# Four output-projection weight slots loaded earlier, key splits held back, and key evacuations reordered in a hybrid decoder layer

**Trace summary.** The page is one execution under the profiler, slowest core; times in us unless marked ns, Lnnn a source line. Parts: engine busy times, 40 slices in busy tenths (PEclk is TensorE's granted clock), DMA queues, the critical chain, the costliest instruction groups (busy, mean ns, idle before and its releaser), DMA issues.

```text
span 379.9 us, 6213 instructions; the slowest of 8 cores (376.1 to 379.9 us)
## 1 busy us (share of the span) xinstructions
PE 363.1 (96%) x2402; PEld 313.5 (83%) x2402; DVE 243.5 (64%) x423; ACT 211.3 (56%) x343; POOL 90.8 (24%) x73
## 2 busy tenths in 40 slices
PE   5999999997999998999989999999999999999993
PEld 4766877775778898899889899799989888889982
DVE  3991497899994999423152311434569888887584
ACT  4990758699799666503004020425458676766554
POOL 3068000004010000970007776592330000000000
PEclk9799999999999999999999999999999999999998
DMA  7991650416044617300899999907999999999301
GB/s 178 332 319 58 220 170 16 152 55 222 0 142 136 221 57 223 112 2 2 274 273 336 343 342 337 296 16 237 278 302 348 313 328 326 334 338 324 142 0 55
DMA packets 22476, 77.50 MB, mean 204 GB/s; under 512 B 2672, under 2 KB 3504, under 8 KB 22320
## 3 DMA queue, kind: packets, MB, share of 16 engines
q1 hardware_dynamic: 21296, 73.70, 59.9%
q10 hardware_dynamic: 1152, 3.41, 2.7%
HBM read 76.58 MB, written 0.52 MB: 203 GB/s over the span
## 4 chain that ended last, share of the span: by engine, by line
PE 68%; DVE 18%; ACT 5%; DMA 4%; issue 2%; POOL 1%; SPq 0%; DVEq 0%; ACTq 0%
PE ps L581 18%; PE ps L1047 8%; PE ps L667 6%; PE ps L946 6%; PE ps L1084 6%; PE ps L797 5%; PE ps L591 4%; DVE w_lo L1412 3%; PE ps L915 3%; DMA raw_gla<-wstream 2%; DVE lru_xc L1512 2%; DMA raw_own<-wstream 1%; DVE lru_ix L1535 1%; PE ps L628 1%; PE ps L1010 1%
## 5 line engine op out<-in xcount | busy, mean ns | idle before, releaser
L507 POOL TENSOR_SCALAR w_hi<-raw_own 128x1024 fp32r<-128x1024 f32 x12 | 15.8, 1318 | 110.7 <-DMA raw_own<-wstream 52.8
L1412 DVE TENSOR_TENSOR w_lo<-raw_own,w_hi 128x1024 fp32r<-128x1024 f32 x28 | 33.7, 1218 | 0.7 <-ACT w_hi L1126 0.7
L1126 ACT ACTIVATE w_hi<-raw_own 128x1024 fp32r<-128x1024 f32 x24 | 25.1, 1049 | 5.0 <-PE ps L1047 2.1
L512 POOL TENSOR_TENSOR w_lo<-raw_gla,w_hi 128x1024 fp32r<-128x1024 f32 x11 | 26.0, 2363 | 0.9
L581 PEld LDWEIGHTS ps<-ht,raw_h 128*128 128x128 f32 x208 | 24.6, 190 | 0.6
L581 PE MATMUL ps<-ht,raw_h 128*128 128x130 f32 x208 | 24.9, 274 | 0.0
L507 POOL TENSOR_SCALAR w_hi<-raw_gla 128x1024 fp32r<-128x1024 f32 x11 | 11.5, 1048 | 50.0 <-DMA raw_gla<-wstream 37.2
L591 PE MATMUL ps<-a_hi,w_hi 128*128 128x512 f32 x64 | 21.0, 409 | 0.0
L581 PEld LDWEIGHTS ps<-h_own,raw_own 128*128 128x128 f32 x160 | 18.5, 190 | 2.8 <-issue 2.8
L1318 ACT ACTIVATE ht<-x,par 128x130 f32<-128x130 f32 x16 | 6.5, 403 | 24.7 <-DVE x L1731 24.7
L591 PE MATMUL ps<-a_lo,w_hi 128*128 128x512 f32 x64 | 19.8, 391 | 0.0
(11 more groups left out here) (288 smaller groups left out, 1003.6 us busy)
## 6 DMA issues: line engine op xcount, KB each, us to landing
raw_own<-wstream SPq DMA_DIRECT2D x53, 512.0 KB, 7.5
raw_gla<-wstream SPq DMA_DIRECT2D x39, 512.0 KB, 9.2
raw_h<-wstream SPq DMA_DIRECT2D x28, 512.0 KB, 7.1
x<-xT SPq DMA_DIRECT2D x7, 512.0 KB, 10.7
raw_own<-xtok SPq DMA_DIRECT2D x7, 512.0 KB, 6.4
raw_h<-wstream ACTq DMA_DIRECT2D x4, 512.0 KB, 7.4
mem_raw<-memT SPq DMA_DIRECT2D x1, 1024.0 KB, 6.1
x<-xown SPq DMA_DIRECT2D x1, 520.0 KB, 7.3
```

Of the source, the lines that this page charges most:

```text
L507: pool.tensor_scalar(w_hi[:, i % SPLIT, :], raw(n)[:, :], 1.0, 1.0, ALU.mult, ALU.mult).then_inc(s_hi["pool"], 1)
L512: pool.tensor_tensor(w_lo[:, SPLIT_AT[n] % SPLIT, :], raw(n)[:, :], w_hi[:, SPLIT_AT[n] % SPLIT, :].bitcast(F32), ALU.subtract).then_inc(s ...
L1126: act.activation(w_hi[:, i % SPLIT, :], raw(n)[:, :], ACT.Identity).then_inc(s_hi["act"], 1)
L1412: dve.tensor_tensor(w_lo[:, i % SPLIT, :], raw(n)[:, :], w_hi[:, i % SPLIT, :].bitcast(F32), ALU.subtract).then_inc(s_lo["dve"], 1)
```

**Starting point.**

| what | value |
| --- | --- |
| time, median of 3 runs | 381.61 us (381.07 to 411.39) |
| time of the profiled execution | 381.89 us |
| its span on the slowest core (core 2) | 379.9 us |
| spans of the 8 cores | 376.1 to 379.9 us |
| TensorE busy | 363.1 us, 96% of the span |
| VectorE busy | 243.5 us, 64% |
| ScalarE busy | 211.3 us, 56% |
| GpSimd busy | 90.8 us, 24% |
| DMA | 77.50 MB, 204 GB/s over the span |
| DMA, 160 to 180 us | 2 GB/s |
| DMA, 180 to 190 and 190 to 200 us | 261 and 275 GB/s |
| DMA, 220 to 240 us | 328 GB/s |

**Reference program.**

```python
h = rmsnorm(x, g_mix); u = h @ w_in
q, k, v, og, gk_lr, xr, xg = split(u)
glog = log_sigmoid(gk_lr @ w_gk + b_gk) / 16
o = gla(q, k, v, glog)                      # chunked gated linear attention, 4 heads
y_gla = rmsnorm_per_head(o) * g_gla_head * silu(og)
hr = rglru(causal_conv4(xr), ...)           # a_t * h_(t-1) + b_t, a scan over 1024 steps
y_lru = hr * gelu(xg)
x = x + concat(y_gla, y_lru) @ w_mix_out    # the "mix" slots
xq = rmsnorm(x) @ w_xq
xk, xv = split(rmsnorm(mem) @ w_xkv)        # 256 memory tokens; the "xk" and "xv" slots
x = x + softmax(xq @ xk.T / 16) @ xv @ w_xo
gate, up = split(rmsnorm(x) @ w_ffn_in)
x = x + (silu(causal_conv3(gate)) * up) @ w_ffn_out
return rmsnorm(x) * g_final
```

**Patch.** The "gla" places are cut from six to two, and four places named "early" are made at the same address range: `mix` slots 0 to 3 go there. The first two wait for the last read of `kk` (`s_vt` 3 and `s_kq` 2), the other two for the third recurrence's copy (`s_y` 3), in place of waiting for the value weights' last use. GpSimd waits for the second scan (`s_scan` 2) before it makes its first key split. On VectorE the two reciprocals and `key(0)`, `key(1)` go ahead of the seven `lev` differences, and `key(5)` and the rest of `xt` 2 change places with others. ScalarE rounds `xt` 2 to 4 after `kd_hi` instead of around it.

```diff
-RAW_PLACES = {"own": 5, "h": 4, "gla": 6}
+RAW_PLACES = {"own": 5, "h": 4, "early": 4, "gla": 2}
...
-        return n >= {"own": 0, "h": SLOT["mix", 0], "gla": SLOT["mix", 5]}[kind]
+        return n >= {"own": 0, "h": SLOT["mix", 0], "early": SLOT["mix", 0], "gla": SLOT["mix", 5]}[kind]
...
-        raw_at = {"own": RAW, "h": A_HI + 16 * KIB, "gla": R2}
+        raw_at = {"own": RAW, "h": A_HI + 16 * KIB, "early": R2, "gla": R2 + 16 * KIB}
...
+                elif place[0] == "early":
+
+                    if place[1] < 2:
+                        sp.wait_ge(s_vt, 3)
+                        sp.wait_ge(s_kq, 2)
+                    else:
+                        sp.wait_ge(s_y, 3)
...
             for n in SPLIT_SLOTS[2:]:
+                if n == SLOT["xk", 0]:
+
+                    pool.wait_ge(s_scan, 2)
...
             round_weights("xt", 1)
-            round_weights("xt", 2)
 
             act.wait_ge(s_y, LRU_TILES)
-            round_weights("xt", 3)
             for c in range(PRE):
                 act.wait_ge(s_kt, c // 2 + 1)
                 act.activation(kd_hi[:, c, :], ps[:, 4 + c // 2, c % 2 * 2 * P:(c % 2 + 1) * 2 * P], ACT.Identity,
                                scale=srec[:, c:c + 1]).then_inc(s_khi, 1)
 
-            round_weights("xt", 4)
+            for c in range(2, 5):
+                round_weights("xt", c)
...
+            dve.wait_ge(s_mstd, 2)
+            dve.reciprocal(m_rstd[:, :], m_rstd[:, :]).then_inc(s_mrec, 1)
+            dve.reciprocal(m_rec[:, :], m_rec[:, :]).then_inc(s_mrec, 1)
+            dve.wait_ge(s_mrec, 2)
+            for i in range(2):
+                key(i)
+
             dve.wait_ge(s_ex_in, 3)
             own_b = bsum[:, :, :].rearrange("p j i -> p (j i)")
             for L, m in enumerate(LEVELS):
...
             ins.then_inc(s_ex_in, 1)
 
-            dve.wait_ge(s_mstd, 2)
-            dve.reciprocal(m_rstd[:, :], m_rstd[:, :]).then_inc(s_mrec, 1)
-            dve.reciprocal(m_rec[:, :], m_rec[:, :]).then_inc(s_mrec, 1)
-            dve.wait_ge(s_mrec, 2)
-            for i in range(4):
+            for i in range(2, 4):
                 key(i)
             rest_weights("xk", 5)
             rest_weights("xt", 0)
...
             rest_weights("xt", 1)
-            rest_weights("xt", 2)
...
+            key(5)
+            rest_weights("xt", 2)
             rest_weights("xt", 3)
-            key(5)
             dve.wait_ge(s_ex, 5)
```

**Predicted.** TensorE, busy 96% of the span, was taken to bound the kernel; gains of 1.7 + 0.7 + 0.9 = 3.3 us, less a few tenths in case another core sets the end, gave 378.5 us, from 376.6 to 381.3.

**After the run.** Change in run time: -0.38%.

The changed kernel takes 380.1 us (median of 9 runs, 379.65 to 380.69); the kernel before takes 381.47 us beside it (median of 9). The ratio is 0.9962 with a 95% interval of 0.9951 to 0.9972, so the change gains 1.4 us: it is real, and less than half of the 3.0 us forecast.

A forecast was written before the change was run, and what follows sets the result against it.

The forecast's parts named there:

- the projection's wait: Output projection: waits 1.7 us for a gla slot issued at the read-out; four slots moved earlier remove it whole.
- the stream of slots starts no later than before, so the gain should reach the end: Behind the projection: TensorE is busy nearly all the time, so the gain of 3.3 us, less a few tenths, reaches the end.
- The hold: Second recurrence's scan: 3.02 us beside GpSimd's key splits against 2.29; holding GpSimd gains 0.7 of 1.3 us at gate logits.
- The key order: Key-by-x products: key(5) comes about 1 us earlier without two w_lo ahead, gaining 0.9 of the 1.0 us wait.
- The path to the other side: Key-by-x products: later exponentials push kd_hi and kd_lo past their start, and the mix slots' wait stays; about 382.5 us.

**Why the prediction was right and wrong.**

**The main cause.** The gain of 1.4 us (381.5 to 380.1 us) comes from the hold of GpSimd and the new order of the key evacuations and splits, and not from the early places. Two stretches became shorter. From the start of the first recurrence's scan to the gate logits the kernel before took 22.6 us (22.7 on one core) and the changed one 21.9 us on all eight cores, and the wait before the gate logits fell from 1.3 to 0.5 or 0.6 us. Between the gate logits and the read-out seven of eight cores became 1.0 to 1.1 us shorter (90.5 to 89.4 us). With the places taken out of the changed kernel the first stretch was still 21.9 us on all eight cores that kept the full clock in these profiles, and the second 89.4 or 89.5 us on seven of them. With the places alone the first was 22.6 or 22.7 us on thirteen of fourteen such cores and the second 90.4 or 90.5 us on all fourteen. The stretch from the read-out to the first xq result, where the places act, took 35.1 us in the mean over eight cores before, 35.0 us after, and 35.0 us with the places alone. That this carries over to the time is argued from these stretches and from the 158.5 to 159.1 us behind them, which no change here moved; no interval of times separates the parts. Single executions in which every core kept the full clock fit: 379.68 us with hold and orders alone, 380.75 us with the places alone.

**The step that failed: "I take the whole 1.7 us" for the projection's wait, and "the stream of slots starts no later than before, so the gain should reach the end".** Two things were wrong in it. First, the 1.7 us were one core's. Over the eight cores of the kernel before, the wait for a gla slot was 1.7, 0.9 and 0.4 us on three and absent on five; with hold and orders alone, so without the early places, it was 0.2 us on two of eight cores.

Second, the change took away that wait but not its source, and the next wait stood close behind it. Four slots did move into the empty 155 to 165 us, but the next stop of the issue order stayed: mix 5 has a place that waits for the read-out, and everything behind it waits too. The queue of core 2, which before carried 293 GB/s from 182 to 187 us, now moved nothing in these 5 us. The stream then began again at the read-out, and the first value slot landed 12.16 us after its issue. GpSimd could split the value slots only from then on, from 201.0 to 215.0 us without a gap, and these splits had run from 201.9 to 215.9 us before. So of the 2.5 us by which the value products began earlier on core 2, 1.3 us were left at the first xq result, and 0.5 us of these lay ahead of the read-out: the wait of 1.7 us brought 0.8 us (36.2 to 35.4 us from the read-out to the first xq result).

The stretch of the values, 13.3 us where nothing waits, took 14.5 to 15.0 us on three cores, and 13.8 to 15.3 us on four of eight cores with hold and orders alone. With the gla places given out later the queue of one core moved 322 GB/s in that gap, GpSimd began 4.5 to 7.1 us after the read-out's last step in place of 12.5 to 17.0 us, and this wait was gone on all six cores that kept the full clock. So the halt of the stream until the read-out is the source of this wait in the changed kernel.

**The hold: 0.7 us forecast, 0.7 us measured.** The second scan takes 2.30 us in place of 3.02 us, and the wait behind it fell by 0.7 to 0.8 us. In the kernel before, GpSimd's split ran from 88.25 to 89.71 us and the scan, shown from 88.85 us, ended at 91.87 us: 2.2 us after the split, or nearly its usual length of 2.29 us. The Trainium skill, page "SBUF — State Buffer", section "SBUF: two separate sides", states that a VectorE operation with two SBUF inputs and a GpSimd operation that reads SBUF lock each other out of a shared port for a whole instruction; by that rule the scan starts when the split ends, and the trace agrees to within 0.2 us. One core shows the reverse: with the places alone and no hold, its split started 0.28 us behind the scan, the scan took 2.29 us, the wait was 0.6 us, and it was GpSimd whose first three splits took 5.29 us in place of 3.49 us. No run had the hold without the new orders, but only the hold acts ahead of the gate logits.

**The key order: 0.9 us forecast, 1.0 to 1.1 us on seven cores, and on the eighth, the slowest, the opposite.** The forecast was that key(5) would come about 1 us earlier, as two splits leave its front, and this is what happened: it ended 56.9 us behind the gate logits before the change and 55.9 us behind them after it, on every core, and the wait of 1.0 us for it went. The start of the key-by-x products did not move (53.6 and 53.7 us after the gate logits), because two waits ahead of it changed places. The one for key(0) went, which the forecast had not counted; it stood at 1.5 or 1.6 us on four cores and at 0.2 us on the slowest. In its place stands a wait for `kd_lo` of up to 1.8 us. The differences end 2.5 us later, so ScalarE's two passes over `lev` end later, then comes its rounding of xt 1, and VectorE makes the rest of xt 1 ahead of `kd_lo`, though its product comes only at 153.8 us. I had named the delay of `kd_lo` as the way to lose and set it aside without working it out.

With the lev differences put first again the stretch from the gate logits to the read-out was 89.1 or 89.2 us on ten cores that kept the full clock, so that part of the change costs 0.3 us. On core 2 TensorE's clock fell to 1.2 GHz behind the idle 1.8 us (granted clock 0.57 over the next 3.7 us); 24 matmuls took 4.61 us in place of 2.97, and this core set the end, 0.5 us behind the next one. Three other cores of the same execution waited 1.8 us too and kept their clock. Over all profiles the fall stood at this place on two of 24 cores of the kernels with the new order, and on none of 32 cores of the kernels without that wait (the kernel before, the places alone, and the differences first). That the wait brings the fall is likely from this, and not shown.

**The path to the other side**, priced at 382.5 us, named two things. That `kd_lo` would come behind the point at which TensorE is ready for the products came true, and costs 0.3 us, or 1.7 us where the clock fell. That the mix slots' wait would stay did not: it went. But its reason, the two gla places that hold up the one issue order, was right, and it showed at the value slots.

**The range** of 376.6 to 381.3 us holds 380.1, and the chance of 0.96 for within 2% was well placed. The forecast of 378.5 us adds up waits of the slowest core and treats them as if the same core in the same condition came back. Of its three terms the hold (0.7 us) and the key order (0.9 us) came out at 0.7 us and, on seven of eight cores, 1.0 to 1.1 us, and the projection's wait (1.7 us) at 0.1 us in the mean.

**What to carry to other kernels.**

Where the time is that of the slowest of several cores, read a wait on every core before you price its removal: one that stood on three of eight here (1.7, 0.9 and 0.4 us) brought 0.1 us in the mean, and the two that stood on all eight (1.3 and 1.0 us) brought 0.7 and 1.0 us. When loads move into an idle stretch of a queue that issues in order, look for the next wait in that order, since the queue stops there, and look for the work right behind the wait that goes, here GpSimd's value splits. When work moves forward on an engine, follow what it pushes back to the next hand-over, here the differences, two passes of ScalarE and one split, and ask which of these is not yet due.

**What the hardware showed that I had not expected.**

**Neighbouring cores get the stream unevenly when it starts again.** When the loads begin again behind the read-out, from 187 to 190 us, core 3 of the changed kernel, whose read-out comes 1.3 us ahead of core 2's, gets 303 GB/s and core 2 gets 3; in the next 4 us they get 371 and 279 (each first line names the columns):

```profile
core 3: us, PE busy (x) PEld busy (x) DVE busy (x) ACT busy (x) POOL busy (x), PEclk, DMA share, GB/s
...
187.00:190.00 3.00, 3.00 (x25) 2.88 (x24) 1.12 (x1) 0.69 (x1) 0.00 (x0) 1.00 0.88 303
190.00:194.00 4.00, 4.00 (x38) 4.00 (x37) 3.96 (x5) 0.00 (x0) 0.00 (x0) 1.00 1.03 371
```

```profile
core 2: us, PE busy (x) PEld busy (x) DVE busy (x) ACT busy (x) POOL busy (x), PEclk, DMA share, GB/s
...
187.00:190.00 3.00, 3.00 (x22) 2.85 (x22) 0.00 (x0) 1.19 (x2) 0.00 (x0) 1.00 0.02 3
190.00:194.00 4.00, 4.00 (x37) 4.00 (x36) 3.86 (x3) 0.10 (x1) 0.00 (x0) 1.00 0.95 279
```

Part of the first figure is only that core 2 has hardly issued anything yet; but the order repeats in each of the four neighbouring pairs. From 187 to 190 us cores 0, 3, 5 and 7 moved 401, 303, 356 and 378 GB/s, and cores 1, 2, 4 and 6, all later at the read-out, 96, 3, 171 and 130. The wait for the split value slots stands on three of these four, and the fourth lost its time to the clock. The Trainium skill, page "HBM Reference", section "Specifications (TRN2)", states that two cores share one memory's bandwidth, about 358 GB/s each when both stream and about 425 alone. The trace fits the sharing (381 GB/s on core 0 from 190 to 194 us, 326 on core 1); no run here had a core streaming by itself, and each core's times count from its own first instruction, so that the neighbour is the cause is argued and not shown.

**The clock also falls with no wait ahead of it.** On core 1 of the changed kernel TensorE is busy without a gap, and its granted clock is 0.50 from 187 to 190 us:

```profile
184.00:187.00 3.00, 3.00 (x22) 2.28 (x20) 0.00 (x0) 0.38 (x1) 0.00 (x0) 0.95 0.00 0
187.00:190.00 3.00, 3.00 (x12) 2.62 (x12) 0.00 (x0) 0.22 (x1) 0.00 (x0) 0.50 0.40 96
```

Ahead of it lie the small matmuls of the read-out. This costs the core 1.7 us between the read-out and the first value matmul (22.6 in place of 20.9), as it did core 0 of the kernel before (clock 0.55 in the same 3 us, 22.5 us), four of fourteen cores with the places alone and three of ten with the lev differences first. It comes and goes between cores of one program, and is as large as anything that the change could win.

**Beside GpSimd's splits VectorE's pair takes 3.87 us in place of 0.89 us.** This is the pair that ends the normalisation of the read-out, with the gla places given out later. GpSimd's `w_lo` ended at 198.32 us and the pair at 198.61 us, so the times fit the same exclusion that the hold removes at the scan. Loading the value slots earlier starts GpSimd earlier, right into the one VectorE operation on which TensorE waits.
